# Bidirectional hybrid encoder on 8 cores: the first two delta heads are prepared inside the input projection

**Profiler page.** One profiled execution on the slowest core, in us unless ns is written; L12 is line 12 of the kernel. 1 busy time (PEld: TensorE's weight loads), 2 busy tenths in 40 slices (PEclk: granted clock), 3 DMA queues, 4 the chain that ended last, 5 costly groups with the idle time before them and its releaser, 6 DMA issues. The chain is left out here.

```text
span 1654.7 us, 21020 instructions; the slowest of 8 cores (1626.5 to 1654.7 us)
## 1 busy us (share of the span) xinstructions
PE 1380.3 (83%) x7851; PEld 1194.0 (72%) x7851; DVE 780.6 (47%) x1606; ACT 626.8 (38%) x1223; POOL 603.7 (36%) x707
## 2 busy tenths in 40 slices
PE   7698888989899953577868676869999997987997
PEld 6698888989799942466767565658898986664443
DVE  3856789697887233356756343242222225141001
ACT  4544436556354533455544224232333332141000
POOL 0002326363521206877585205653555553000000
PEclk9799799999899976789989766978999998887999
DMA  7234252433304421332211105332333330862670
GB/s 224 81 97 129 67 163 77 129 102 81 96 28 134 141 59 44 59 85 53 53 36 36 22 1 192 105 137 102 128 127 128 128 127 0 272 211 102 246 261 13
DMA packets 124871, 176.93 MB, mean 107 GB/s; under 512 B 49963, under 2 KB 107979, under 8 KB 113635
## 3 DMA queue, kind: packets, MB, share of 16 engines
q1 hardware_dynamic: 78819, 153.26, 29.8%
q10 hardware_dynamic: 45952, 22.34, 4.9%
HBM read 154.17 MB, written 21.41 MB: 106 GB/s over the span
## 5 line engine op out<-in xcount | busy, mean ns | idle before, releaser
L1117 DVE SCALAR_TENSOR_TENSOR in_cacc<-in_cbuf,in_cw,in_cacc 128x128 f32<-128x128 f32 (+1 forms) x664 | 276.5, 484 | 11.8 <-ACT in_cacc L852 9.2
L110 PE MATMUL ps<-in_xh,in_wh 128*128 128x330 f32 (+3 forms) x752 | 253.5, 339 | 11.9 <-DVE in_wl L956 11.1
L111 PE MATMUL ps<-in_xl,in_wh 128*128 128x330 f32 (+3 forms) x752 | 245.0, 328 | 0.0
L112 PE MATMUL ps<-in_xh,in_wl 128*128 128x330 f32 (+3 forms) x752 | 244.5, 327 | 0.0
L2114 POOL TENSOR_TENSOR l_wl<-l_raw,l_wh 128x2048 fp32r<-128x2048 f32 x40 | 184.7, 4620 | 158.2 <-ACT l_wh L2253 158.2
L110 PEld LDWEIGHTS ps<-in_xh,in_wh 128*128 128x128 f32 (+2 forms) x752 | 144.3, 192 | 13.0 <-DVE in_wl L956 11.1
L111 PEld LDWEIGHTS ps<-in_xl,in_wh 128*128 128x128 f32 (+2 forms) x752 | 144.7, 192 | 0.8
L112 PEld LDWEIGHTS ps<-in_xh,in_wl 128*128 128x128 f32 (+2 forms) x752 | 144.1, 192 | 0.3
L2359 DVE TENSOR_TENSOR xown<-xown_t 128x384 f32<-128x384 f32 x32 | 46.6, 1455 | 195.8 <-ACT xown_t L2283 195.7
L2253 ACT ACTIVATE l_wh<-l_raw 128x2048 fp32r<-128x2048 f32 x40 | 76.4, 1910 | 106.0 <-PE ps L112 98.7
L1386 POOL TENSOR_TENSOR gd_inv<-gd_inv,gd_tmp 88x126 f32<-88x126 f32 (+22 forms) x248 | 103.4, 417 | 19.4
(11 more groups left out here) (332 smaller groups left out, 3010.3 us busy)
## 6 DMA issues: line engine op xcount, KB each, us to landing
l_raw<-arg_w SPq DMA_DIRECT2D x32, 1024.0 KB, 5.1
l_w<-arg_w SPq DMA_DIRECT2D x16, 2048.0 KB, 9.0
in_raw<-arg_w_in SPq DMA_DIRECT2D x25, 1024.0 KB, 7.8
scr<-in_tok ACTq DMA_DIRECT2D x52, 256.0 KB, 2.4
l_raw<-arg_w_out SPq DMA_DIRECT2D x8, 1024.0 KB, 7.0
xt<-rows SPq DMA_DIRECT2D x8, 768.0 KB, 10.2
xt<-scr SPq DMA_DIRECT2D x11, 512.0 KB, 6.0
mix<-arg_xt SPq DMA_DIRECT2D x8, 524.0 KB, 9.0
```

The costliest lines, as they stand in the source:

```text
L110: pe.matmul(out, wh, xh, start=first, stop=False)
L111: pe.matmul(out, wh, xl, start=False, stop=False)
L112: return pe.matmul(out, wl, xh, start=False, stop=last)
L1117: ins = dve.scalar_tensor_tensor(out=out, in0=src, scalar=weight(v, j), in1=out, op0=ALU.mult, op1=ALU.add)
```

**Old kernel.**

- median of 3 runs: 1671.29 us (1666.1 to 1672.92)
- profiled execution, own time: 1656.43 us
- its span, slowest core (core 5): 1654.7 us; the others 1626.5 to 1653.4 us
- granted clock, median of the dies: 0.904 (die 0), 0.892 (die 1)
- core 5 busy: PE 83%, DVE 47%, ACT 38%, POOL 36%

**Reference program.**

```python
def even_mixer(x, w_in, ...):
    z, xbc, dt_raw, qkv, gate, a_raw, b_raw = split_cols(x @ w_in, EVEN_SPLITS)
    xbc = silu(centred_depthwise_conv(xbc, ssd_conv_w) + ssd_conv_b)
    ...
    y = (y_f + y_b + ssd_d * xs).reshape(bsz, s, SSD_INNER) * silu(z)
    y_a = rms_norm(y.reshape(bsz, s, SSD_GROUPS, -1), ...)
    qkv = silu(centred_depthwise_conv(qkv, gdn_conv_w))
    q, k, v = split_cols(qkv, (GDN_INNER, GDN_INNER, GDN_INNER))
    q = l2_normalize(q) * GDN_HEAD_DIM ** -0.5
    k = l2_normalize(k)
    ...
    o = gated_delta_scan(q, k, v, g[0], beta[0]) + flip(gated_delta_scan(flip(q), ..., beta[1]))
    y_b = rms_norm(o, gdn_norm_w) * silu(gate)
    return concatenate([y_a, y_b]) @ w_out

def gated_delta_scan(q, k, v, g, beta):      # in chunks
    decay = masked_exp_tril(cumsum(g))
    lower = where(strict, einsum('nbhid,nbhjd->nbhij', k * beta, k) * decay, 0.0)
    t_inv = triangular_solve(lower + eye, eye, lower=True, unit_diagonal=True)
    u, w = t_inv @ v_beta, t_inv @ (k_beta * exp(g_cs))
    qk = einsum('nbhid,nbhjd->nbhij', q, k) * decay
    ...                                       # the scan over chunks
```

**Modification.** The preparation becomes a set of functions shared by both phases, over lists of buffers whose first two heads live in one tensor, `begun`; in the front phase that tensor holds the buffers of the convolution and the SSD scan until these are done. In the front the slots of head 0 run behind the gate groups 1 to 8 (three slots a group) and those of head 1 behind groups 10 to 17, on PSUM banks 5 to 7. GpSimd does both substitutions at the end of its front part, and the product with z goes from GpSimd to VectorE. The delta phase starts at stage 2.

```diff
+BEGUN = 2
+def load_kq(sp, delta, h):
+    ...
+    sp.dma_start(delta.kraw[:, :, :], delta.scr[...k of head h...]).then_inc(delta.s_kq, 16)
+    sp.dma_start(delta.qhat(h)[:, :, :], delta.scr[...q of head h...]).then_inc(delta.s_kq, 16)
+def prepare_products(pe, delta, h, b0):
+    ...                                   # as in phase_gdn, banks b0 + 0..2
+    return [(0, turned, 0), (1, turned, 1), (2, turned, 2), (4, gram, 0), (5, gram, 1), (6, gram, 2),
+            (9, between, 0), (10, between, 1), (13, between, 2), (13, rows, 0), (15, rows, 1)]
+def prepare_functions(act, delta, h, b0):
+    ...
+    return [(0, masks, 0), (1, turned_out, 0), (2, turned_out, 1), (3, turned_out, 2),
+            (5, masks, 1), (10, exps, 0), (11, exps, 1), (11, masks, 2),
+            (14, exps, 2), (14, diagonal_out, 0), (15, diagonal_out, 1), (16, diagonal_out, 2),
+            (17, store_blocks), (20, load_blocks)]
+def prepare_masks(dve, delta, h, b0):
+    ...
+    return [(5, masked, 0), (6, masked, 1), (7, masked, 2),
+            (11, decayed, 0), (12, decayed, 1), (15, decayed, 2)]
 phase_front
+        FIRST_ROWS = M
+        SLOTS_A_GROUP = 3
+        FIRST_SLOT_AT = (1, 10)
+        LAST_SLOT = 24
+        def slots_at(t, g):
+            G = first_group[t.n] + g - first_group[FIRST_ROWS]
+            return [(h, SLOTS_A_GROUP * (G - G0), SLOTS_A_GROUP * (G - G0) + SLOTS_A_GROUP)
+                    for h, G0 in enumerate(FIRST_SLOT_AT) if G >= G0]
 sync, among the loads of the slabs
-                    if j == 20:
+                    if j == 23:
                         sp.wait_ge(s_diag, NW * QS)
+                        sp.wait_ge(s_bank6, USES * QS)
+                        load_kq(sp, delta, 0)
+                        ...
+                    if j == 24:
+                        sp.wait_ge(delta.s_pt, 3)
+                        load_kq(sp, delta, 1)
+                    if j == 26:
+                        sp.wait_ge(delta.s_pt, 6)
+                        load_kq(sp, delta, 2)
                     load_w(j)
+                store_inverses(sp, delta, 0)
 gpsimd
-                for s in range(QS):
-                    ...
-                    pool.tensor_tensor(out, out, gated[:, s % 2], ALU.mult).then_inc(s_zy, 1)
+                ...
+                pool.wait_ge(s_conv, M)
+                ...
+                substitute(pool, delta, 0)
+                substitute(pool, delta, 1)
 tensor
+                        if t.n == FIRST_ROWS and g == 0:
+                            pe.wait_ge(s_part, UNITS * QS)
+                            pe.wait_ge(s_taken6, USES * QS)
+                            pe.wait_ge(s_dadd, NW * QS)
+                        if t.n >= FIRST_ROWS:
+                            for h, first, last in slots_at(t, g):
+                                slots(products[h], first, last, h)
 scalar
+                        if t.n == FIRST_ROWS and g == 0:
+                            act.wait_ge(s_ssq, sum(len(x.units) for x in turns if x.squares))
+                            act.wait_ge(s_eps, 2)
+                            act.activation(delta.rn[:, :, :], mem["ssq"][:, :, :], ACT.Sqrt, bias=delta.eps6[:, 0:1]
+                                           ).then_inc(delta.s_rn, 1)
+                            act.wait_ge(s_bank6, USES * QS)
+                            act.wait_ge(s_conv, M)
+                            ...
+                        if t.n >= FIRST_ROWS:
+                            for h, first, last in slots_at(t, g):
+                                ...
+                                slots(functions[h], first, last, h)
 vector
+                    if t.n == M - 1:
+                        ...                # 1/sqrt of the sums of squares
+                        dve.wait_ge(s_conv, M)
+                        ...
+                        unit_length(dve, delta, 0)
+                    if t.rows:
+                        for g in range(NW):
+                            if g == NW - 1:
+                                low(stream.index(t.slab) + RAW)
+                            for h, first, last in slots_at(t, g):
+                                if h == 1 and first == 0:
+                                    ...
+                                    unit_length(dve, delta, 1)
+                                slots(masks[h], first, last, h)
+                        if t.name == "z":
+                            gate_by_z(t.col // SLAB)
 phase_gdn
-            for n in range(GDN_H + STAGES - 1):
+            for n in range(BEGUN, GDN_H + STAGES - 1):
                 body(*(n - k if 0 <= n - k < GDN_H else None for k in (0, 2, 3, 4)))
+                load_inverses(0)
                 stages(sp, body)
```

More of the change, by code:

```diff
@@ L185, with chunk_of @@
 PAST = ("gt", "lt")
-def phase_front(nc, A, mem):
+STRICT = ("lt", "gt")
+B = 32
+NB = P // B
+HB = B // 2
+LN = 2 * (B - 1) + 1
+U = NT + NW
+DIRS = (range(0, NT), range(NT, U))
+QUADS = ((0, 0, 4), (0, 4, NT), (1, NT, U))
+NQ = len(QUADS)
+GRAMS = ((0, 1), (2, 3), (4, 5, 6, 7))
+ROWS = U * NB
+STAGES = 5
+KEEP, VALS, UTS, NTS = STAGES, 3, 3, 3
+BEGUN = 2
+HEAD_SIZE = (NT + U + 2 * NW + U) * P
+BEGUN_SIZE = BEGUN * HEAD_SIZE + 2 * B * B + 2 * B * HB
+def chunk_of(u):
+    return u if u < NT else u - NT
@@ new lines, in key_at, with __init__, sem, qhat @@
+def key_at(t):
+    return 2 * t if t < NW else NW + t
+class Delta:
+    def __init__(self, nc, A, mem):
+        self.nc, self.mem, self.ps, self.ident, self.sems = nc, mem, mem["ps"], mem["ident"], []
+        flat = mem["begun"]
+        self.khat, self.kqt, self.qk, self.nt = [], [], [], []
+        for h in range(BEGUN):
+            at = h * HEAD_SIZE
+            for ring, shape in ((self.khat, (NT,)), (self.kqt, (U,)), (self.qk, (2, NW)), (self.nt, (U,))):
+                n = math.prod(shape) * P
+                a = flat[:, at:at + n]
+                ring.append(a.rearrange("p (t i) -> p t i", i=P) if len(shape) == 1 else
+                            a.rearrange("p (d t i) -> p d t i", d=2, i=P))
+                at += n
+        at = BEGUN * HEAD_SIZE
+        self.low = flat[0:2 * ROWS, at:at + 2 * B * B].rearrange("p (q r k) -> p q r k", q=2, r=B)
+        at += 2 * B * B
+        self.inv = flat[0:2 * ROWS, at:at + 2 * B * HB].rearrange("p (q r m) -> p q r m", q=2, r=B)
+        self.rn, self.eps6 = mem["rn"], mem["eps6"]
+        self.kraw = mem["xown"][:, :].rearrange("p (t i) -> p t i", t=NT)
+        self.diagonal = mem["xown_t"][:, 0:U * B].rearrange("p (u k) -> p u k", u=U)
+        self.qhat_begun = mem["xt1"][:, 2 * D:2 * D + NW * P].rearrange("p (t i) -> p t i", t=NW)
+        self.low_d, self.inv_d = A["low"], A["inv"]
+        self.scr = A["scr"].rearrange("(t p) n -> p t n", p=P)
+        self.s_i0 = self.sem("i0")
+        self.s_rn = self.sem("rn")
+        self.s_sp = self.sem("sp")
+        self.s_kq = self.sem("kq")
+        self.s_hat = self.sem("hat")
+        self.s_pt = self.sem("pt")
+        self.s_kqt = self.sem("kqt_done")
+        self.s_kk = self.sem("kk")
+        self.s_km = self.sem("km")
+        self.s_am = self.sem("am_done")
+        self.s_seg = self.sem("seg")
+        self.s_exp = self.sem("exp")
+        self.s_nt = self.sem("nt_done")
+        self.s_qk = self.sem("qk_done")
+        self.s_pnf = self.sem("pnf")
+        self.s_nf = self.sem("diagonal_done")
+        self.s_lo = self.sem("lo")
+        self.s_li = self.sem("li")
+        self.s_ln = self.sem("ln")
+        self.s_go = self.sem("go")
+        self.s_xi = self.sem("xi")
+    def sem(self, name):
+        self.sems.append(self.nc.alloc_semaphore(name=f"delta_{name}"))
+        return self.sems[-1]
+    def qhat(self, h):
+        return self.qhat_begun if h <= BEGUN else self.qhat_later
@@ new lines, in column, with row_bank, query_quads, slots @@
+def column(mem, name, t, c):
+    return mem[name][:, t, c:c + 1]
+def row_bank(h, g):
+    return 2 if g == 0 else (NQ * h + 1) % 2
+def query_quads(Q):
+    return 2 * (Q // NQ) + (1 if Q % NQ < 2 else 2)
+def slots(items, first, last, h):
+    if h is not None:
+        for n, item, *args in items:
+            if first <= n < last:
+                item(*args)
+def load_kq(sp, delta, h):
+    if h >= GDN_H:
+        return
+    sp.dma_start(delta.kraw[:, :, :], delta.scr[:, :, SCR["k"] + h * P:SCR["k"] + (h + 1) * P]).then_inc(delta.s_kq, 16)
+    sp.dma_start(delta.qhat(h)[:, :, :], delta.scr[:, 0:NW, SCR["q"] + h * P:SCR["q"] + (h + 1) * P]).then_inc(delta.s_kq, 16)
@@ new lines, in prepare_products, with turned, gram, between @@
+def prepare_products(pe, delta, h, b0):
+    r, rn_ = h % KEEP if h is not None else 0, h % NTS if h is not None else 0
+    def turned(g):
+        src, first, n = ((delta.khat[r], 0, 4), (delta.khat[r], 4, 4), (delta.qhat(h)[:, :, :], 0, NW))[g]
+        pe.wait_ge(delta.s_hat, h * 2 + g // 2 + 1)
+        if g == 0 and h > 0:
+            pe.wait_ge(delta.s_nf, 3 * h)
+            pe.wait_ge(delta.s_exp, NQ * h)
```

(112 more changed lines are left out.)

372 lines of the change are left out of this document (162 added, 210 removed).

**Estimate beforehand.** The second substitution's end on GpSimd was to bound the front: head 0's finish at 646 instead of 671.7 saves 26 us, plus perhaps 4 behind it, about 30 in all, 1671 to 1641 us; range 1621 to 1660.

**After the run.** Change in run time: -0.56%.

The changed kernel took 1661.31 us (median of 20 runs), the kernel before 1671.28 us in the same session: ratio 0.9944, 95% interval 0.9928 to 0.996. So 9 to 10 us were gained where 30 were forecast, and 1661 lies just above the range. The profiled execution was that of 1664.55 us; its slowest core (core 5) has a span of 1662.8 us, at a granted clock of 0.880. For the last two kernels of the experiments one die ran at a lower clock in nearly every execution, of the kernel before too, so they have no ratio and are compared by positions in their traces and by the cores of the other die.

What follows compares the result with a forecast made beforehand.

Steps and rivals of the forecast that it cites:

- both substitutions had to end before the front does: GpSimd in the front: when the second substitution ends is what counts; forecast near 638 us.
- The stall for head 0's keys: TensorE in the gate slabs: waits some 10 us, until 537, for VectorE's convolution and a load behind a weight slab.
- the sum of the slots: Gate slabs: two heads cost TensorE about 9 us each, head 1 starts nine groups after head 0, TensorE through near 620.
- a group with slots takes about 3.8 us: TensorE's gate groups: 2.9 us apart before, about 3.8 us each with a head's slots.
- 33 us from a head's keys to its substitution: Front: 28.1 us before with free engines, put at 33 when spread over seven groups with ScalarE table changes.
- 2 x 9 us: TensorE in the gate slabs: the slots of the two heads cost about 9 us each.
- The start of the second substitution: GpSimd in the front: head 1's blocks land near 605 us, and its substitution ends near 638.
- The allowance of 8 us: From the end of the front to head 0's finish: 8 us, so 646 in place of 671.7.
- the 4 us more behind it: Delta phase: the second substitution being done in advance gives perhaps 4 us more, since the next stage waits for nothing.
- The way to the other side that was named: Gate slabs: engine waits of 2.5 us over 16 groups, GpSimd slowed; front ends near 680, time 1685 us; slower 0.06.

Runs made afterwards that it cites:

- the last two kernels of the experiments: The changed kernel again, unaltered, 1679.36 us; and the changed kernel without the 62 steps of each of the front's two substitutions, 1660.87 us.

**Why the prediction was wrong.**

The main cause of the measured outcome: of the 53.5 us that the change took away between the end of the input projection and the start of head 0's finish (78.1 us before, 24.6 after, medians of 8 cores), the gate slabs took back 50.0 by becoming 117 us long in place of 67. What the finish waits for is the second substitution on GpSimd, and in the stretched groups head 1's blocks were ready for it only 103.4 us behind the first gate group, where the forecast had 81. The start of the first finish gained only 3.5 us. Another 5 us came after it, with head 1's inverse at hand (head 1's finish started 9.2 us earlier), so the scans ended 8.6 us earlier, and the kernel gained 9 to 10 us.

- That both substitutions had to end before the front does, and that the second one's end counts, was right. On the slowest core it ended at 665.1 us, 20 us after the gates. With the steps of both left out, which leaves the gates as long as they were, head 0's finish started 18.9 us earlier, and the median span of cores 0 to 3 fell from 1638.8 to 1619.9 us.
- The stall for head 0's keys was put at some 10 us, and it was 11.2 us on that core, 7.9 to 11.5 over all. The forecast had both VectorE's convolution and the load behind a weight slab in it. With the keys loaded ahead of the slab the stall was 7.4 us on every core, so the convolution makes most of it and the load 0.9 us at the median (3.9 on the slowest core); the second substitution started no earlier.
- The step that failed is the sum of the slots: "a group with slots takes about 3.8 us", and 33 us from a head's keys to its substitution. On the slowest core nine groups took 46.7 us from head 0's first slot to head 1's, 5.2 each, which put head 1 some 12 us late; and from the keys to the substitution 44.2 us passed, not 33, which put its blocks another 11 us late. (The 3.8 is itself a slip: 2.9 us for a group and 9 us of slots over eight groups make 4.0.)
- Only TensorE's own work was in those terms, 2 x 9 us. In the kernel before, TensorE was busy for 25.2 us in the two stretches that were read, at a granted clock of 0.67, which is about 17 us at the full clock; so the 18 us hold for the full clock alone. The second of these stretches:

```profile
630.00:660.00 30.00, 10.73 (x43) 7.17 (x41) 13.13 (x33) 8.57 (x25) 25.18 (x53) 0.67 0.08 18
```

- In the gates the work took 16 us on the slowest core. The rest is hand-over. Besides the first stall there are seven waits in which TensorE stood still, 16.3 us in all: 5.3 us for head 1's keys, 2.9 us for each head's turned keys, 2.6 us for the last weight slab and 2.4 us in small ones. About 5 us more went into three groups of which a part ran at 1.2 GHz after a wait (4.3 to 4.8 us against 3.0). 27.5 of waits, 16 of work and 5 of clock make 48.5 of the 50 us.
- Head 1's keys came late because VectorE does three things in a fixed order there: the low part of a weight slab, which waits for ScalarE's high part (582.3 us), the product with z (584.5), and only then the keys (586.2), while TensorE had come to them at 582.2. ScalarE's high part was itself late: the slab's last group had ended at about 576.5 us, but ScalarE stood still from 577.4 until two of its own stores had landed (579.3), and only then issued the load of head 0's diagonal blocks. The 2.6 us for the last weight slab have a like origin at head 1's blocks: ScalarE issued their store at 626.6, it landed at 629.3, the load went out, and the high part followed at 630.2. The kernel with these loads on another queue was not run, so what that would give isn't shown.
- The start of the second substitution was forecast for 605 us, that is 81 us behind the first gate group, and was 103. Before it GpSimd stood idle for 11.7 us on the slowest core. With head 1's slots moved from group 10 to group 7 the gap closed, the second substitution started 10.4 us and the scans ended 8.4 us earlier, while the gates shortened by 5.9; with head 0's slots moved from group 1 to 4 the gates shortened by 10.1 us and the scans ended only 5.3 earlier. So the gates' length acts through head 1's start, not through the gates' end.
- The block's end itself is not what costs. With head 1's substitution moved into the delta phase head 0's finish started 16.9 us earlier, but head 1's only 4.5, since its inverse came later, the scans ended 1.5 us earlier, and the kernel was no faster than the changed one (ratio to before 0.9969, 0.9935 to 1.0003, against 0.9944). In all the kernels measured the last of the scans starts 289 to 293 us behind head 1's finish, and 316 to 333 us behind head 0's.
- The allowance of 8 us from the end of the front to head 0's finish (measured 5.8) and the 4 us more behind it (measured 5) were right in size.
- The way to the other side that was named, engines that wait for each other at the slots (2.5 us in each of 16 groups, 40 us) and a GpSimd slowed by VectorE, is what happened, at a part of its price: 16.3 us of such waits and 5 us in GpSimd's first substitution. The front ended at 665 and not at 680.

Whether a better placing reaches the forecast wasn't tried; only single moves were.

**What to carry to other kernels.**

Work put between the groups of a busy engine can cost far more than its busy time (here 50 us for 16): a hand-over to another engine and back that has less time than it needs stops the busy engine. Walk the slots engine by engine, and for each ask what the other engine does first in program order (here a weight slab's low part before the keys), and whether it stands still for a transfer of its own (here ScalarE, for its stores to land). When a serial chain on another engine must end inside the stretch, place the start of its last piece first, and lay the rest of the slots around it; and read such positions on all cores, counted from one event, before a term is taken from one of them.

**What the runs showed of the hardware.**

GpSimd and VectorE held each other up in the substitution. Timeline of core 5 of the changed kernel, a slab's low part on VectorE and the steps on GpSimd beside it:

```profile
596.60 2.29 DVE L1319 TENSOR_TENSOR in_wl<-in_raw,in_wh 128x2048 fp32r<-128x2048 f32 x1 [8.54 <-ACT in_wh L1119]
```

```profile
596.15 0.46 POOL L464 TENSOR_TENSOR begun<-begun,xt 88x126 f32<-88x126 f32 x1
596.69 2.48 POOL L461 TENSOR_TENSOR xt<-begun 88x120 f32<-88x120 f32 x1
```

A step of about 0.4 us took 2.48 and ended 0.3 us after VectorE's did. The first substitution took 37.3 us in the front and 32.7 before on core 5; the product with z took VectorE 0.94 us alone and 1.80 where GpSimd started beside it. The Trainium skill, SBUF — State Buffer, section "SBUF: two separate sides", says that VectorE with two inputs in SBUF, against a GpSimd instruction that reads SBUF, and GpSimd take a shared pair of ports as an exclusive lock for a whole instruction; the trace agrees. In the changed kernel the 5 us cost nothing, since GpSimd then waited for head 1. With head 1's slots moved to group 7 that wait was gone, the first substitution still took 37.4 to 37.9 us, and the 5 us lay ahead of the second.

Each change between Silu and Exp cost ScalarE one table load of 1.28 us:

```profile
566.11 1.28 ACT L1164 ACT_TABLE_LOAD   x1
567.40 0.39 ACT L1164 ACTIVATE in_outer<-ps 128x256 f32<-128x256 f32 x1
567.97 1.28 ACT L373 ACT_TABLE_LOAD   x1 [0.18 <-ACT in_outer L1164]
```

The Trainium skill, ScalarE: Activation LUTs, section "What ACT_TABLE_LOAD costs", has 1283 ns for the load and 1380 ns more for a drain. The first agrees; of a drain these rows show 0.18 us at most. So a change is taken here at 1.3 to 1.5 us.
